# Reloading the residual from the SyncE queue instead of the GpSimd queue

**Profiler page.** The page is one execution under the profiler, slowest core; times in us unless marked ns, Lnnn a source line. Parts: engine busy times, 40 slices in busy tenths (PEclk is TensorE's granted clock), DMA queues, the critical chain, the costliest instruction groups (busy, mean ns, idle before and its releaser), DMA issues.

```text
span 2595.7 us, 33343 instructions
## 1 busy us (share of the span) xinstructions
PE 2431.4 (94%) x12144; PEld 2070.0 (80%) x12144; DVE 1687.4 (65%) x2635; ACT 1059.0 (41%) x1818; POOL 205.2 (8%) x227
## 2 busy tenths in 40 slices
PE   7899999999799969999999998978999999989995
PEld 3577788788688747999999998966788788868884
DVE  4977667666466774666666666159666666656676
ACT  3544444444233442443334444125444444433334
POOL 3000000000000110010011110110000000000002
PEclk9999999999899979999999999989999999999997
DMA  9245544547655422312222224022554543576531
GB/s 360 81 144 178 174 142 160 186 156 276 240 213 212 168 97 76 125 51 61 61 61 61 61 61 151 26 105 98 163 162 150 172 145 130 198 300 243 219 130 75
DMA packets 245124, 381.11 MB, mean 147 GB/s; under 512 B 16641, under 2 KB 158137, under 8 KB 243462
## 3 DMA queue, kind: packets, MB, share of 16 engines
q1 hardware_dynamic: 231726, 335.71, 37.3%
q0 software_dynamic: 10816, 43.00, 5.5%
q10 hardware_dynamic: 2456, 0.75, 0.1%
HBM read 262.93 MB, written 116.47 MB: 146 GB/s over the span
## 4 chain that ended last, share of the span: by engine, by line
PE 70%; DVE 15%; DMA 5%; issue 4%; ACT 3%; POOL 1%; SPq 1%; DVEq 0%; ACTq 0%; POOLq 0%
PE bank L466 21%; PE bank L467 20%; PE bank L468 20%; DMA h_dram<-stage_lo 3%; DVE u_lo L543 2%; PE bank L2395 2%; PE bank L2393 2%; PE bank L2391 2%; POOL acc L959 1%; DVE stage_lo L1717 1%; DVE ada_lo L1732 1%; PE bank L2411 1%; DVE h L1725 1%; PE bank L2413 1%; DVE wraw L570 1%
## 5 line engine op out<-in xcount | busy, mean ns | idle before, releaser
L466 PE MATMUL bank<-ops,u_hi 128*128 128x512 f32 x1232 | 489.3, 397 | 20.9 <-ACT g L1142 10.7
L543 DVE TENSOR_TENSOR u_lo<-wraw,u_hi 128x512 fp32r<-128x512 f32 (+2 forms) x532 | 318.8, 617 | 273.5 <-ACT u_hi L537 272.2
L467 PE MATMUL bank<-ops,u_hi 128*128 128x512 f32 x1232 | 486.7, 395 | 0.0
L468 PE MATMUL bank<-ops,u_lo 128*128 128x512 f32 x1232 | 484.1, 393 | 0.0
L466 PE MATMUL bank<-xn_hi,w_hi 128*128 128x384 f32 x1152 | 388.2, 337 | 15.7 <-DVE xn_lo L2230 9.7
L537 ACT ACTIVATE u_hi<-wraw 128x512 fp32r<-128x512 f32 (+2 forms) x532 | 291.6, 567 | 269.0 <-PE bank L468 183.9
L467 PE MATMUL bank<-xn_lo,w_hi 128*128 128x384 f32 x1152 | 386.0, 335 | 0.0
L468 PE MATMUL bank<-xn_hi,w_lo 128*128 128x384 f32 x1152 | 385.9, 335 | 0.0
L466 PEld LDWEIGHTS bank<-ops,u_hi 128*128 128x128 f32 x1232 | 235.1, 191 | 83.5 <-ACT g L1142 11.9
L468 PEld LDWEIGHTS bank<-ops,u_lo 128*128 128x128 f32 x1232 | 234.7, 190 | 50.8
L467 PEld LDWEIGHTS bank<-ops,u_hi 128*128 128x128 f32 x1232 | 234.8, 191 | 47.6
(11 more groups left out here) (288 smaller groups left out, 4486.4 us busy)
## 6 DMA issues: line engine op xcount, KB each, us to landing
h_dram<-stage_hi SPq DMA_DIRECT2D x154, 256.0 KB, 2.4
h_dram<-stage_lo SPq DMA_DIRECT2D x154, 256.0 KB, 2.8
ada_raw<-in_w_ada POOLq DMA_DIRECT2D x96, 256.0 KB, 3.1
raw<-in_w_in SPq DMA_DIRECT2D x48, 512.0 KB, 4.7
wraw<-in_w_ffn_gate SPq DMA_DIRECT2D x44, 512.0 KB, 4.0
wraw<-in_w_ffn_up SPq DMA_DIRECT2D x44, 512.0 KB, 4.9
wraw<-in_w_ffn_down SPq DMA_DIRECT2D x48, 384.0 KB, 4.3
w_ada_sb<-in_w_ada SPq DMA_DIRECT2D x6, 2048.0 KB, 16.5
```

Of the source, the lines that this page charges most:

```text
L466: nc.tensor.matmul(out, hi, mov_hi, start=first, stop=False, skip_group_check=True)
L467: nc.tensor.matmul(out, hi, mov_lo, start=False, stop=False, skip_group_check=True)
L468: return nc.tensor.matmul(out, lo, mov_hi, start=False, stop=last, skip_group_check=True)
L543: nc.vector.tensor_tensor(unit(u_lo, u, n), unit_source(u, n), unit(u_hi, u, n).bitcast(F32), ALU.subtract).then_inc(u_lo_ready, 1)
```

**Timings so far.**

| | us |
|---|---|
| median of 3 runs (2597.45 to 2599.92) | 2598.64 |
| the profiled execution, its own time | 2597.45 |
| its span in the trace | 2595.7 |
| TensorE matmuls busy | 2431.4 (94%) |
| TensorE weight loads busy (beside the matmuls) | 2070.0 (80%) |
| VectorE busy | 1687.4 (65%) |
| ScalarE busy | 1059.0 (41%) |
| GpSimd busy | 205.2 (8%) |

**Computes.**

```python
def _swiglu(x, w_gate, w_up, w_down):
    return (jax.nn.silu(x @ w_gate) * (x @ w_up)) @ w_down

xn = _modulate(_rms(x, g_ffn1), ada[:, 0], ada[:, 1])
x = x + 0.5 * ada[:, 2][:, None] * _swiglu(xn, w_ffn1_gate, w_ffn1_up, w_ffn1_down)
# ... the mixer, added to x ...
xn = _modulate(_rms(x, g_ffn2), ada[:, 6], ada[:, 7])
x = x + 0.5 * ada[:, 8][:, None] * _swiglu(xn, w_ffn2_gate, w_ffn2_up, w_ffn2_down)
```

**Change tried.** The two loads of x2 go from GpSimd's program to SyncE's. On GpSimd each waited for the last up round's event that frees its destination (E_P5 for the first half, E_P6 for the second). On SyncE the first half is issued behind stage store 2, ahead of slot F and stage store 3; the second half behind the wait for all stage stores and the load of slot H (`load_slot(f, 0, 6)`), ahead of the sample loads and of the weights for down round 1. The two semaphores become one that counts both.

```diff
--- before.py
+++ after.py
@@ -298,7 +298,7 @@
     wraw_loaded = [sem(f"wraw_loaded{i}") for i in range(4)]
     slot_loaded = {name: sem(f"slot_loaded{name}") for name in "ABCDEFGH"}
     hs_loaded = [sem(f"hs_loaded{i}") for i in range(3)]
-    x2_loaded = [sem(f"x2_loaded{i}") for i in range(2)]
+    x2_loaded = sem("x2_loaded")
     stage_stored = [sem(f"stage_stored{i}") for i in range(3)]
     hs_stored = sem("hs_stored")
     x_spilled = sem("x_spilled")
@@ -715,6 +715,7 @@
                 load_slot(f, 0, 3)
                 load_slot(f, 0, 4)
                 store_stage(f, g, 2)
+                sp.dma_start(x2[:, 0:KH, :], x_dram[:, 0:KH, :]).then_inc(x2_loaded, 16)
                 after(E_P3[1])
                 load_slot(f, 0, 5)
                 stores_after(f, g)
@@ -723,6 +724,7 @@
                     sp.wait_ge(stage_stored[s], 32 * count * (3 if s == 0 else 2))
                 sp.wait_ge(hs_stored, 32 * count)
                 load_slot(f, 0, 6)
+                sp.dma_start(x2[:, KH:KT, :], x_dram[:, KH:KT, :]).then_inc(x2_loaded, 16)
                 load_samples(1)
                 load_samples(2)
 
@@ -973,18 +975,10 @@
                             pool.wait_ge(ada_mm, 2 * FIRST + n - 1)
                         pool.dma_start(ada_raw[n % 2][:, :], w[k * P:(k + 1) * P, col:col + HALF])\
                             .then_inc(piece_loaded[n % 2], 16)
-            def load_x2(f):
-
-                for rr, event in ((0, E_P5[1]), (1, E_P6[1])):
-                    pool.wait_ge(ffn_mm, done(f, ROUNDS - 1, event))
-                    rows = slice(rr * KH, (rr + 1) * KH)
-                    pool.dma_start(x2[:, rows, :], x_dram[:, rows, :]).then_inc(x2_loaded[rr], 16)
-
             pool.wait_ge(x_turned, 12)
             nc.gpsimd.memset(rg_sb[:, :, :, :], 0.0).then_inc(rg_zeroed, 1)
             add_squares(0)
             load_pieces(0)
-            load_x2(0)
             add_squares(1)
 
             pool.wait_ge(xn_lo_ready, 2 * KT + 1)
@@ -1004,7 +998,6 @@
                     nc.gpsimd.tensor_tensor(gg[:, cols], gg[:, cols], sig[:, c, :], ALU.mult).then_inc(branch_gated, 1)
             add_squares(2)
             load_pieces(1)
-            load_x2(1)
             add_squares(3)
 
         @block.scalar
@@ -1903,7 +1896,7 @@
                     unit_lo(dve, f, g, 15)
                     if not more:
                         sample_update(0)
-                    dve.wait_ge(x2_loaded[rr], 16 * (f + 1))
+                    dve.wait_ge(x2_loaded, 32 * f + 16 * (rr + 1))
                     if rho > 0:
                         dve.wait_ge(x_written, written - XW_ROUND)
                     dve.wait_ge(ffn_mm, done(f, g, E_P2[0]))
```

**Outcome.** The edit cost 0.53% of the run time.

| | before | changed |
|---|---|---|
| median of 5 runs, us | 2597.74 (2596.74 to 2599.92) | 2610.42 (2608.42 to 2615.77) |
| the profiled execution: its own time / its span, us | 2597.45 / 2595.7 | 2612.78 / 2611.1 |
| ratio, with its 95% interval | | 1.0053 (1.0042 to 1.0065) |

The changed kernel is 12.7 us slower. The two medians alone give a ratio of 1.0049; 16 executions of the changed kernel are on record, and their median is 2611.0 us. The spans of the two profiled executions differ by 15.4 us.

The account below looks back on a forecast made before the run. It took transfers to bound the core around the change, though TensorE does most work. Weights landing later cost two FFNs 2 x 3.3 = 6.6 us; with some perhaps absorbed it said 2604.5 us, range 2598 to 2610.

Parts of the forecast that it names:

- the transfers bound this stretch: Around the change, 620 to 660 us, transfers at 400 to 440 GB/s bound the core; the two x2 loads take 5.9 us each.
- the first stop of TensorE: TensorE's 8.50 us idle time, ended by a stage buffer's store landing at 661.3; claimed to go, that store landing some 9 us earlier.
- the second half would add 5.9 us ahead of the weights: Behind slot H, the second x2 load delays the next round's weights: they land at 684.4 - 2 + 5.9 = 688.3.
- all stores would land about 2 us earlier in both FFNs: ScalarE's wait for all stage stores was to end about 2 us earlier than 672.8, the same taken for two FFNs.
- the second stop's growth: TensorE's 6.14 us wait for the next round's down weights ends 3 to 4 us later; 3.3 us per FFN in the sum.
- nothing freed on GpSimd or VectorE lies on the path: Work freed on GpSimd or VectorE by moving the loads was to bring no gain on the delayed path.
- The way to the other side: All stage stores drain 8 us earlier instead of 2, each FFN gains 2 us, time 2594.5; chance of faster 0.16.

**Why the prediction was right in its direction and wrong in its size.**

The forecast was 2604.5 us (2598 to 2610), 6.6 us slower by its sum; measured were 2610.42 us, 12.7 us slower. Times below that are given "after the mark" count from ScalarE's last stage copy of an h block in each FFN, which waits for VectorE and not for a transfer.

**The main cause.** The second x2 half (2304 KB) now moves between the last stage store and the weights of down round 1, at a time when TensorE waits for those weights. The time from "all stores landed" to the weights grew from 11.65 to 17.30 us in the first FFN and from 11.92 to 18.74 us in the second. With that one load put behind the samples and the weights, and all else as in the changed kernel, the kernel took 2600.41 us: 10.4 of the 12.7 us were gone. What makes this cost count in full is that the stage stores hardly land earlier in return. With the second half moved alone and the first left on GpSimd, all stores had landed 4.45 and 3.79 us earlier than before, and the kernel lost only 3.6 us. With the first half moved as well, it is taken out of a time in which the transfer engines then stand partly idle (for 4.0 us more than before in the first FFN and 6.7 us in the second), and moves instead among the last stores.

**That the transfers bound this stretch, and that the first stop of TensorE would pass to the next stage block: right.** The prediction had TensorE's first stop vanish and another begin one tile later, since the next stage copy would wait instead. In the first FFN the first stop fell from 8.50 to 2.15 us and a new one of 5.53 us came behind it. ScalarE's wait for that stage buffer ended 20.81 us after the mark before and 14.45 us after it in the changed kernel, but the next one then lasted 9.06 us where it had lasted 3.43. The prediction put the first of these at about 9 us earlier; it was 6.4 us in the first FFN and 3.3 us in the second. Its sum does not use that size. It read the transfers as running at 400 to 440 GB/s from 620 us on; the slice from 620 to 625 us has 321 GB/s, and they are that fast only from 625 us on.

**That the second half would add 5.9 us ahead of the weights: right in the first FFN (5.65), somewhat low in the second (6.82).** Two times 5.9 is 11.8; measured were 12.5.

**That all stores would land about 2 us earlier in both FFNs: this is the step that failed.** It was 1.1 us earlier in the first and 2.3 us later in the second. Against the 4 us of credit (two times 2), that is a debit of 1.2 us, a miss of 5.2 us; with the 0.7 us of the step above it accounts for the distance from 11.8 - 4 = 7.8 to the 13.6 us seen at the weights. The forecast's 6.6 is lower than 7.8 because it put the second stop's growth at 3.3 us for each FFN, where its own landing time gave 3.9, without a reason; 1.4 us of the 13.6 were in fact given back between the FFNs. Two things were left out of the 2 us, for which the prediction gives no working:

- With one load of 5.9 us less ahead of the last stores, they would land 5.9 us earlier if the transfers never paused. But without the two early loads the queue ran dry: the transfer engines were busy for 60% of the 10 us around the mark in the first FFN and 67% in the second, where before it was all of them. I read this idle time as what uses up most of the 5.9 us. Less the 4.0 us of idle time of the first FFN they leave 1.9 us earlier, and 1.1 was measured; less the 6.7 us of the second they give 0.8 us later, and 2.3 was measured. But no run holds the places of the loads fixed and changes the idle time alone.
- The second FFN was taken to be like the first. It is not: before, GpSimd issued the first half there at 2254.87, ahead of the last up round's weight loads at 2255.39, while in the first FFN it came at 620.43, behind them and behind slot A. In the second FFN the load so used time in which the transfer engines had little else, and in the changed kernel they were busy for 55% of that time instead of 89%. With the first half alone moved, the first FFN lost nothing and the second 5.2 us at the weights; all stores were 4.0 us later there, of which the extra idle time in that run, 1.8 us, is less than half. With both halves on SyncE's queue but early, so that in the second FFN the first starts 8.0 us later than before and both stay ahead of every stage store, the engines were idle for 2.9 us more and all stores were 3.3 us later. So lost slack alone can cost that much; what share of the 4.0 us comes from the first half's place among the stores stays open.

**That nothing freed on GpSimd or VectorE lies on the path: right as far as the runs go.** With both loads off GpSimd but early on SyncE, the kernel did not gain (2600.21 against 2598.09 us).

**That the queue as such does not matter**, which the prediction took for granted, holds to about 2 us: with both loads in SyncE's queue, but early, the kernel took 2600.21 against 2598.09 us, with an interval that touches 1. The Trainium skill says in "DMA: Bandwidth & Descriptors", section "Issuing engines are not separate DMA queues", that transfers started by the scalar, sync or gpsimd engine all run on the same 16 DMA engines and interleave. The run agrees, and so do the rates before, 400 to 440 GB/s from 625 us on with both queues at work and 408 to 421 GB/s from 650 to 660 us with SyncE's alone.

**The way to the other side** was that all stores would drain 8 us earlier because the queue is empty when they are issued. The changed kernel is not like that: they drained 4.5 to 6.8 us earlier in the first FFN, and 3.5 to 3.8 us in the second, only where the first half kept its old place and the second was moved away. With that, and with the second half behind the weights, the kernel took 2589.33 against 2597.01 us.

**What to carry to other kernels.**

Where transfers bound a stretch, ask of each load two things: does it fill time in which the transfer engines would be idle, and does it stand between a wait and the load that ends that wait. A load with a late deadline (this one is first needed inside the round whose weights it held up) belongs behind the load that the compute waits for; an early one must not be taken out of slack. And when a change acts in two places of a program that look alike, read the rows of both: here the same edit cost 4.5 us in one and 9.1 us in the other.

**What was not expected.**

Most of the relief from moving a load out of a full stretch depended on where the other load was: all stores landed 4.45 and 3.79 us earlier with the second half moved alone, but 1.12 us earlier and 2.29 us later with both moved. The effects of the two halves do not add at the weights of down round 1 (4.6 and 2.6 us later alone, 13.6 us together); the times, 5.8 and 3.6 us alone and 12.7 together, point the same way, but their intervals do not settle it. And with the first half left on GpSimd and the second put behind the weights, these came 10.5 us earlier in both FFNs together, yet the median fell by only 7.7 us. The profiled execution was one of the faster ones: it took 2586.68 us where the median is 2589.33, and its span is 10.8 us shorter than that of the kernel before, which fits the 10.5.
